# Rotary embedding of a fused two-block transformer kernel: the halves of the heads swapped by transfers inside SBUF instead of by matmuls

## What was changed

A second copy of each projected tile, with neighbouring groups of 32 partitions exchanged, is written by SyncE's queue: four transfers of 32 x 512 words for a tile, two for the single head of ki. They are issued in `w_land`, ahead of the weight chunk that follows the use of their own chunk, and wait for ScalarE's copy. The sign of the rotation goes into the sine table. The ten rotation matmuls and their places in the auxiliary banks go. The copies lie in tiles 29 to 36 of A, where the normalised input was.

```diff
-    c[:, C_SIN:C_SIN + T] = np.sin(ang.astype(np.float64))
+    side = np.where(np.arange(P)[:, None] % HD < HD // 2, -1.0, 1.0)
+    c[:, C_SIN:C_SIN + T] = side * np.sin(ang.astype(np.float64))
...
+        turned = [av(29 + n % 8)[:, 0] for n in range(10)]
+        ROPES = [("kiw", 0)] + [("qi", i) for i in range(4)] + [("k", 0)] + [("q", i) for i in range(4)]
+        roped = [kiw] + [qiT[:, i, :] for i in range(4)] + [kraw] + [qT[:, i, :] for i in range(4)]
...
-        aplan = ([("n0", "D"), ("mod", "D"), ("mod", "D"), ("kirot", "D"), ("wiT", "D")] + [("qirot", "D")] * 4
-                 + [("idx", "A")] * 24 + [("gmod", "D"), ("krot", "D")] + [("qrot", "D")] * 4
+        aplan = ([("n0", "D"), ("mod", "D"), ("mod", "D"), ("wiT", "D")] + [("idx", "A")] * 24 + [("gmod", "D")]
                  + [("kb", "D"), ("vtok", "A")] + [("pool", "D")] * 4)
...
+            ROPES_OF = {0: (0,), 1: (1, 2), 2: (3, 4), 3: (5,), 4: (6, 7), 5: (8, 9)}
+
+            def turn_halves(n):
+
+                if n >= 2:
+                    sp.wait_ge(s_rot[n % 2], 64 * (n // 2) - 32 * (n % 2 == 0))
+                took(sp, *ROPES[n])
+                for to in range(0, P if n else HD, 32):
+                    of = to ^ 32
+                    sp.dma_start(turned[n][to:to + 32, :], roped[n][of:of + 32, :]).then_inc(s_rot[n % 2], 16)
+
             def w_land(w):
                 src, k, n = chunks[w]
                 if w >= RAWS:
                     used(sp, w - RAWS)
+                    for rope in ROPES_OF.get(w - RAWS, ()):
+                        turn_halves(rope)
                 sp.dma_start(raw[:, (w + 2) % RAWS, 0:k * n], src).then_inc(s_raw[(w + 2) % RAWS], 16)
...
             took(pe, "kiw", 0)
-            mm(abegin("kirot")[0:HD, :], rot64[0:HD, 0:HD], kiw[0:HD, :], start=True, stop=True).then_inc(s_aux, 1)
...
-            for i in range(2):
-                turn("qirot", i, rot64, qiT[:, i, :], ("qi", i))
             chunk([("qi", 2), ("qi", 3)])
-            for i in range(2, 4):
-                turn("qirot", i, rot64, qiT[:, i, :], ("qi", i))
...
-            turn("krot", 0, rot64, kraw, ("k", 0))
-            turn("qrot", 0, rot64, qT[:, 0, :], ("q", 0))
             chunk([("ga", 2), ("ga", 3)])
-            for i in range(1, 4):
-                turn("qrot", i, rot64, qT[:, i, :], ("q", i))
...
-            def rope(dst, src, name, i, parts=P, cos=cosT, sin=sinT, tmp=(t1, t2)):
-                rot = afilled(dve, name, i)
-                link(v.tensor_tensor(tmp[0][0:parts, :], src, cos[0:parts, :], ALU.mult))
-                v.tensor_tensor(tmp[1][0:parts, :], rot[0:parts, :], sin[0:parts, :], ALU.mult).then_inc(aevD, 1)
-                atook(dve, name, i)
-                return v.tensor_tensor(dst, tmp[0][0:parts, :], tmp[1][0:parts, :], ALU.add)
+            def rope(dst, n, parts=P):
+                took(dve, *ROPES[n])
+                src = roped[n]
+                link(v.tensor_tensor(t1[0:parts, :], src[0:parts, :], cosT[0:parts, :], ALU.mult))
+                dve.wait_ge(s_rot[n % 2], 64 * (n // 2 + 1) - 32 * (n % 2 == 0))
+                link(v.tensor_tensor(t2[0:parts, :], turned[n][0:parts, :], sinT[0:parts, :], ALU.mult))
+                return v.tensor_tensor(dst, t1[0:parts, :], t2[0:parts, :], ALU.add)
```

More of the change, by code:

```diff
@@ L437, in build @@
         s_hh, s_hl = sem("s_hh"), sem("s_hl")
+        s_rot = [sem("s_rot0"), sem("s_rot1")]
         s_ki, s_qi = sem("s_ki"), sem("s_qi")
@@ L459, in build @@
         s_kr, s_kt, s_kta, s_v2, s_v2b = (sem("s_kr"), sem("s_kt"), sem("s_kta"), sem("s_v2"), sem("s_v2b"))
-        s_qb, s_qrot, s_qT, s_angw, s_tabw = (sem("s_qb"), sem("s_qrot"), sem("s_qT"), sem("s_angw"), sem("s_tabw"))
+        s_qb, s_qrot, s_qT = sem("s_qb"), sem("s_qrot"), sem("s_qT")
         s_qk2, s_msk2, s_nb2, s_exp2, s_pn2 = (sem("s_qk2"), sem("s_msk2"), sem("s_nb2"), sem("s_exp2"), sem("s_pn2"))
@@ L684, in _ @@
             for n, (dst, quarter) in enumerate(((sinw, 0.0), (cosw, 0.25))):
-                reduce_angle(dst, angw, turnw, tmpw, quarter).then_inc(s_angw, 1)
+                reduce_angle(dst, angw, turnw, tmpw, quarter).then_inc(s_ang, 1)
             full(g, "kva0")
@@ L927, in _ @@
                 elif k == 6:
-                    act.wait_ge(s_angw, 2)
-                    f(sinw, sinw, ACT.Sin).then_inc(s_tabw, 1)
-                    f(cosw, cosw, ACT.Sin).then_inc(s_tabw, 1)
+                    act.wait_ge(s_ang, 4)
+                    f(sinw, sinw, ACT.Sin).then_inc(s_tab, 1)
+                    f(cosw, cosw, ACT.Sin).then_inc(s_tab, 1)
                 took(act, "y", k)
@@ L1289, in _ @@
             ins.then_inc(s_aux, 1)
-            def turn(name, i, rot, src, of):
-                took(pe, *of)
-                mm(abegin(name, i), rot, src, start=True, stop=True).then_inc(s_aux, 1)
-            for i in range(2):
-                turn("qirot", i, rot64, qiT[:, i, :], ("qi", i))
             chunk([("qi", 2), ("qi", 3)])
-            for i in range(2, 4):
-                turn("qirot", i, rot64, qiT[:, i, :], ("qi", i))
             def index_pair(n):
@@ L1951, in _ @@
             dve.wait_ge(s_trig, 16)
-            took(dve, "kiw", 0)
-            rope(kid[0:HD, :], kiw[0:HD, :], "kirot", 0, HD).then_inc(s_ki, 1)
+            rope(kid[0:HD, :], 0, HD).then_inc(s_ki, 1)
             v.tensor_scalar(small[:, 48:80], afilled(dve, "wiT")[:, 0:32], 8 ** -0.5, None, ALU.mult).then_inc(aevD, 1)
@@ L1957, in rope_qi @@
             def rope_qi(i):
-                took(dve, "qi", i)
                 if i:
                     dve.wait_ge(s_qi, i)
-                rope(qiT[:, i, :], qiT[:, i, :], "qirot", i).then_inc(s_qi, 1)
+                rope(qiT[:, i, :], 1 + i).then_inc(s_qi, 1)
             rope_qi(0)
@@ L2018, in _ @@
             v.tensor_tensor(gtcol, gm[:, 0:8], col("b_ada", 16, 8), ALU.add).then_inc(aevD, 1)
[L2019 to L2022, removed]
+            link(rope(kraw, 5))
+            rope(qT[:, 0, :], 6).then_inc(s_qr, 1)
             dve.wait_ge(s_cs, 6)
@@ L2033, in _ @@
                 dve.wait_ge(s_qr, i)
-                took(dve, "q", i)
-                rope(qT[:, i, :], qT[:, i, :], "qrot", i).then_inc(s_qr, 1)
+                rope(qT[:, i, :], 6 + i).then_inc(s_qr, 1)
             v.tensor_tensor(kraw, kraw, afilled(dve, "kb"), ALU.mult).then_inc(aevD, 1)
@@ L2279, in _ @@
             dve.wait_ge(s_qb, 2)
-            dve.wait_ge(s_tabw, 2)
+            dve.wait_ge(s_tab, 4)
             q8 = qtok.rearrange("p (h d) -> p h d", h=8)
```

## The computation

```python
def rope(x, pos):
    d = x.shape[-1]
    half = d // 2
    freqs = ROPE_THETA ** (-jnp.arange(half, dtype=jnp.float32) / half)
    ang = pos.astype(jnp.float32)[:, None] * freqs[None, :]
    cos = jnp.cos(ang)[None, :, None, :]
    sin = jnp.sin(ang)[None, :, None, :]
    xf = x.astype(jnp.float32)
    x1, x2 = xf[..., :half], xf[..., half:]
    out = jnp.concatenate([x1 * cos - x2 * sin, x2 * cos + x1 * sin], axis=-1)
    return out.astype(x.dtype)
...
        h = rms_norm(x, norm_w[l]) * (1.0 + scale[:, None, :]) + shift[:, None, :]
        proj = jnp.einsum('bsd,de->bse', h, w_in[l])
        u_pool, g_pool, q, k, v, g_attn, qi, ki, wi = jnp.split(proj, split_points, axis=-1)
        pool_out = pool_mixer(u_pool, w_pool[l], pool_scale[l]) * jax.nn.silu(g_pool)
        q = rope(rms_norm(q.reshape(B, S, N_HEADS, HEAD_DIM), q_norm_w[l]), pos)
        k = rope(rms_norm(k.reshape(B, S, N_KV_HEADS, HEAD_DIM), k_norm_w[l]), pos)
        v = v.reshape(B, S, N_KV_HEADS, HEAD_DIM)
        qi = rope(qi.reshape(B, S, N_IDX_HEADS, IDX_DIM), pos)
        ki = rope(ki[:, :, None, :], pos)[:, :, 0, :]
        attn_out = dsa_attention(q, k, v, qi, ki, wi) * jax.nn.silu(g_attn)
```

## The kernel as it stood

| | |
|---|---|
| median of 3 runs | 565.31 us (564.08 to 570.36) |
| the profiled execution, its own time | 563.17 us |
| span of its slowest core | 561.4 us |
| TensorE busy | 495.2 us (88%) |
| VectorE busy | 367.6 us (65%) |
| ScalarE busy | 227.5 us (41%) |
| span 60 to 92 us: TensorE, granted clock | busy 27.99 of 32 us, 0.91 |
| span 92 to 124 us | busy 32.00 of 32 us, 1.00 |
| span 124 to 175 us | busy 49.54 of 51 us, 0.93 |
| span 175 to 221 us | busy 46.00 of 46 us, 1.00 |
| DMA, share of the 16 engines in 60 to 92 us | 0.51 |

### Profiler output for the unedited kernel

One profiled execution on the slowest core, in us unless ns is written; L12 is line 12 of the kernel. 1 busy time (PEld: TensorE's weight loads), 2 busy tenths in 40 slices (PEclk: granted clock), 3 DMA queues, 4 the chain that ended last, 5 costly groups with the idle time before them and its releaser, 6 DMA issues.

```text
span 561.4 us, 6809 instructions; the slowest of 8 cores (550.8 to 561.4 us)
## 1 busy us (share of the span) xinstructions
PE 495.2 (88%) x2495; PEld 330.4 (59%) x2495; DVE 367.6 (65%) x841; ACT 227.5 (41%) x400; POOL 118.3 (21%) x117
## 2 busy tenths in 40 slices
PE   0657988999998999999999999866866999999995
PEld 0234664568876886455688899745435935444432
DVE  1651795569958997988258678899895463333233
ACT  3231314453334224757436554337664442222123
POOL 0000000000000164299720005826372000000000
PEclk9969798999899999699999999979776899999999
DMA  8993381204022242000061212960958299999900
GB/s 234 329 346 137 117 277 75 75 4 145 4 75 75 76 161 102 1 1 2 0 225 75 76 50 96 312 239 2 318 232 298 71 336 318 322 343 346 364 11 20
DMA packets 12209, 88.28 MB, mean 157 GB/s; under 512 B 1472, under 2 KB 2256, under 8 KB 4752
## 3 DMA queue, kind: packets, MB, share of 16 engines
q1 hardware_dynamic: 11616, 86.11, 45.2%
q0 software_dynamic: 560, 1.74, 1.1%
HBM read 87.58 MB, written 0.26 MB: 156 GB/s over the span
## 4 chain that ended last, share of the span: by engine, by line
PE 73%; DVE 16%; DMA 6%; ACT 2%; issue 2%; SPq 0%; DVEq 0%
PE ps L1171 11%; PE ps L1711 11%; PE ps L1173 10%; PE ps L1172 10%; DVE A L2204 5%; DMA raw<-in_stream_dram 4%; PE ps L1406 4%; PE ps L1434 3%; DVE A L2308 2%; PE ps L1717 2%; DMA R<-in_xT_dram 2%; PE ps L1309 2%; PE ps L1398 2%; PE ps L1198 2%; PE ps L1698 1%
## 5 line engine op out<-in xcount | busy, mean ns | idle before, releaser
L1171 PE MATMUL ps<-Bh,whi 128*128 128x512 f32 (+2 forms) x208 | 88.0, 423 | 9.7 <-DVE wlo L1804 6.7
L1173 PE MATMUL ps<-Bh,wlo 128*128 128x512 f32 (+2 forms) x208 | 83.8, 403 | 0.0
L1172 PE MATMUL ps<-Bl,whi 128*128 128x512 f32 (+2 forms) x208 | 83.7, 402 | 0.0
L1171 PEld LDWEIGHTS ps<-Bh,whi 128*128 128x128 f32 (+2 forms) x208 | 40.3, 194 | 26.4 <-issue 8.5
L750 ACT ACTIVATE whi<-raw 128x2048 fp32r<-128x2048 f32 (+2 forms) x19 | 34.0, 1790 | 46.1 <-DMA raw<-in_stream_dram 46.1
L1172 PEld LDWEIGHTS ps<-Bl,whi 128*128 128x128 f32 (+2 forms) x208 | 40.2, 194 | 9.8 <-issue 1.5
L1173 PEld LDWEIGHTS ps<-Bh,wlo 128*128 128x128 f32 (+2 forms) x208 | 39.8, 192 | 9.8 <-issue 0.8
L629 POOL COPY A<-A 128x1 f32<-128x1 f32 x4 | 2.7, 667 | 196.2 <-ACT A L870 179.1
L2204 DVE SCALAR_TENSOR_TENSOR A<-A,vec 128x66 f32<-128x66 f32 x108 | 38.9, 425 | 0.0
L1804 DVE TENSOR_TENSOR wlo<-raw,whi 128x2048 fp32r<-128x2048 f32 (+2 forms) x18 | 38.2, 2124 | 0.3 <-ACT whi L750 0.3
L1171 PE MATMUL ps<-Ar,whi 128*128 128x512 f32 x72 | 29.8, 414 | 6.7 <-DVE Ar L2248 5.2
(11 more groups left out here) (368 smaller groups left out, 1056.5 us busy)
## 6 DMA issues: line engine op xcount, KB each, us to landing
raw<-in_stream_dram SPq DMA_DIRECT2D x23, 1024.0 KB, 5.9
A<-in_stream_dram SPq DMA_DIRECT2D x6, 2048.0 KB, 24.7
A<-in_stream_dram SPq DMA_DIRECT2D x10, 1024.0 KB, 15.4
rawt<-in_stream_dram SPq DMA_DIRECT2D x5, 2048.0 KB, 21.2
Rf<-in_stream_dram SPq DMA_DIRECT2D x3, 2048.0 KB, 22.1
A<-in_gate_dram SPq DMA_DIRECT2D x4, 1024.0 KB, 10.2
Bhf<-in_stream_dram SPq DMA_DIRECT2D x2, 2048.0 KB, 23.0
Blf<-in_stream_dram SPq DMA_DIRECT2D x2, 2048.0 KB, 19.5
```

The costliest lines, as they stand in the source:

```text
L1171: mm(dst, wh, xh, start=start, stop=False)
L1172: mm(dst, wh, xl, start=False, stop=False)
L1173: return mm(dst, wl, xh, start=False, stop=stop)
```

## Timing with the edit

Slower: a run takes 1.5% more time than it did.

| | kernel before | changed kernel |
|---|---|---|
| median | 566.53 us (4 runs, 564.08 to 570.36) | 575.83 us (4 runs, 572.93 to 577.17) |
| ratio | 1 | 1.0148, 95% interval 1.0106 to 1.019 |
| slowest core of the profiled run | 561.4 us | 575.4 us |
| TensorE instructions | 2495 | 2475 |
| granted clock of TensorE, all cores of the profiled run | 0.931 to 0.949 | 0.901 to 0.922 |

The account below looks back on a forecast made before the run. TensorE was taken to bound the kernel, busy almost throughout. With 5.5 us lost to the late relu and 6 us won back behind it, the forecast was no change: 565.2 us, range 560 to 571.5.

Parts of the forecast that it names:

- TensorE gets nearly 6 us back after 150 us: Turns of k and first q (1.82 us), and 4 us of the last three turns' stretch, leave TensorE after time 150.
- VectorE splits chunk 3 near 88 and the early saving is lost: Before 90: qi 0 and 1 transfers land near 82, the split comes some ten us late, cancelling TensorE's early saving.
- Chunk 5 goes out near 91 and the first relu starts near 98: Chunk 5, issued at 82.8 before, lands six us later; relu moves from 92.24, TensorE stalls at the fourth index product.
- The 6 us won behind the stall cover the 5.5 lost: Whole-kernel balance: 5.5 us lost at the fourth index product, 6 won back behind it; about 565 us, no change.
- The strongest way to the slower side: Late transfers also hold VectorE's index sums and later chunks: 5 us more lost, 571.5 us; slower by over 1%: 0.14.
- Small transfers passing the large ones, for 4 us won: In the transfer queue, small transfers overtake large ones, winning some 4 us; chance of faster by over 1%: 0.09.

## Afterwards

### Why the prediction was wrong

**The outcome.** The forecast was 565.2 us with a range of 560 to 571.5 and no change; it is 575.83 us beside 566.53, slower by 1.5% (ratio 1.0148, 1.0106 to 1.019; a second measurement gave 1.0052, 0.9963 to 1.0141). The main cause is that the transfers for qi were put into the queue that brings the weights, ahead of the weight chunks. The attention starts at 219.5 us before the change and at 227.0 behind it (means of the eight cores; 225.7 in the second measurement). With the weight chunk issued first in each step, and nothing else changed, it starts at 219.7. With ki and qi turned by TensorE again and only k and q exchanged by transfers it starts at 212.8: so the early transfers cost 14.2 us there, of which the order in the queue is 7.3, against the 6.7 us that those of k and q bring. The traces put the rest down to the late landing of the exchanged qi 0: with the weights first in the queue and the split of chunk 3 ahead of the ropes as well, TensorE still waits 6.1 to 7.6 us for that rope, by core, and the attention starts at 220.0.

**TensorE gets nearly 6 us back after 150 us: right.** The reasoning was that five turns and a wait for their bank disappear. With only k and q exchanged by transfers the attention starts 6.7 us earlier than before the change, and the kernel takes 561.68 us (ratio 0.993, 0.9896 to 0.9965).

**VectorE splits chunk 3 near 88 and the early saving is lost: right, though the landing before it was missed.** The transfers for qi 0 and 1 were put at 82; the exchanged qi 0 was multiplied at 86.2, after a wait of 12.2 us for it. Its transfers stood in the queue behind a chunk and two gate transfers, 1 MB each. The split began at 89.7, 13.9 us later than before. The Trainium skill, "DMA: Bandwidth & Descriptors", section "Queues, rings and completion order", says that each DMA engine consumes the descriptors of a ring in their order; the trace agrees, with 2.0 us from issue to landing as the median of these transfers and 12.1 us as the longest. With the split alone moved ahead of the ropes the kernel still took 571.41 us (ratio 1.0112, 1.0043 to 1.0181): most of this delay is hidden while chunk 5 is late.

**Chunk 5 goes out near 91 and the first relu starts near 98: this is the step that failed.** Chunk 5 went out at 96.85 and the relu started at 103.8; over the cores the relu is 11 us later than before, where 5.5 were in the sum. Two things were missed.
- The sum charged chunk 5 with the eight transfers ahead of it, and not chunk 4 with the eight ahead of that one, nor chunk 3 with the two of ki. Chunk 4 left at 79.1 instead of 68.1 and was rounded at 89.4 instead of 84.1. ScalarE copies qi 2 and 3 only behind that rounding (end 92.3, not 87), and the transfers ahead of chunk 5 wait for these copies: the first of them was issued at 91.9, where the forecast had 87. So the delay is passed on from one chunk to the next through two engines.
- An issue was taken as 0.45 us, eight of them as 3.6. The eight ahead of chunk 5 took 4.94 us, with no large transfer in flight (0.62 each), and those ahead of chunk 4 took 7.08 behind the gate weights: there the first took 1.9, the last 1.2 and the six between about 0.6 each.

Of the 6 us by which chunk 5 missed its forecast, the copies are thus about 5 and the issues about 1.

**The 6 us won behind the stall cover the 5.5 lost: the size failed with it.** From the first relu to the attention the changed kernel took 124.9 us in one trace and 123.3 in the other, where the kernel before took 128.1 and the one with only k and q exchanged 121.7. So 3.2 to 4.9 us came back where 6.5 were to be had. Part of the rest is the clock: on one core of the second trace the index products behind the stall ran at a granted clock of 0.91 where the kernel before had 1.00, which over their 32 us is 2.9 us of work (an estimate from these two numbers). A lower mean is a share of time at 1.2 GHz instead of 2.4 GHz: right behind a wait the matmuls of 512 columns start 0.43 us apart, and later 0.23. The Trainium skill, "TensorE: Matmul & The Clock Gate", Part 1, says that TensorE falls to 1.2 GHz when it has been idle and rises again with work; the trace agrees, as on that core waits of 13.2 and 5.7 us came just before.

**The strongest way to the slower side was half right.** It was that the late transfers also hold VectorE's index sums and the later chunks, for 571.5 us (5 us on top of 565.2 are 570.2, so its own sum was 1.3 us off). The later chunks were held, as above. VectorE's sums were not what held the changed kernel: on every core VectorE waited for the first relu, 2.4 to 2.9 us, before it began the first sum. That mechanism only shows when the rest is mended: with the weights first in the queue and the split ahead of the ropes, the first relu was on time (91.5) and the attention still started at 220.0, as the product with the gate weights, 5.3 us on VectorE, had moved behind the ropes of qi 0 and 1 and the first index sum from 91.9 to 99.2.

**Small transfers passing the large ones, for 4 us won: did not happen.** In SyncE's queue the first transfers of qi landed behind the weights and gates. Issued from GpSimd's queue, which has no weights in it, the exchanged ki was still used only 8 us after its issue (66.9 and 75.1) and qi 0 at 78.8; the longest took 9.1 us to land on that core. The kernel took as long as before the change (ratio 0.9989, 0.9955 to 1.0024), and the attention started at 218.2, 5.4 us later than with only k and q exchanged. So an own queue removes the wait of the weights, but not all of the wait for the exchange.

**Left open.** The loss at the start of the attention is 6.3 to 7.6 us and that of the time 9.3 us. Behind that start the cores took 341.4 us on average in the first trace of the changed kernel, 336.4 in the second and 336.7 before the change. From 180 to 340 us the first trace had a mean clock of 0.96, and its slowest core 0.77 from 220 to 260, where the second and the kernel before both had 0.98. So of the mean growth of the span, 12.3 us in the first trace and 6.0 in the second, only 7.6 and 6.3 lie ahead of the attention and were traced to the transfers; whether the change has a part in the lower clock behind it, no run shows.

### What to carry to other kernels

A transfer that moves work off the busiest engine is not free if it is issued in the queue that feeds this engine: look at what stands behind it, and at the waits that it brings into a queue whose transfers needed none so far. Follow each delayed load through the engines up to the next load that waits for its result, as the delays add up from chunk to chunk. Apply such a change where the operand has slack: here the exchange pays for k and q, whose ropes are needed long after their products, and not for qi, whose ropes are on the path.

### What the runs showed of the hardware that was not expected

- Eight issues of small SBUF to SBUF transfers on SyncE took 4.94 us with no large transfer in flight and 7.08 us behind two transfers of 1 MB (5.7 to 7.1 over the cores). One issue of gate weights in the kernel before took 0.45 us.
- GpSimd's queue lands the same transfers in 2.0 us (median), as SyncE's does. But a queue of their own does not free them from the loads of the other queue: with these in flight the longest took 8.8 to 11.5 us, by core.
- VectorE takes 0.69 us for the product with the sines, with the turned operand in PSUM before and in SBUF now: the operand's place makes no difference at 128 x 512 in float32.
- A stall costs TensorE more than its length: 105 to 137 us at 0.91 instead of 1.00 behind 19 us of waits.
